# Loads without waits, conditioning under the experts' choice and a final norm in three transfers in a two-layer diffusion trunk

**Profile.** One profiled execution on the slowest core, in us unless ns is written; L12 is line 12 of the kernel. 1 busy time (PEld: TensorE's weight loads), 2 busy tenths in 40 slices (PEclk: granted clock), 3 DMA queues, 4 the chain that ended last, 5 costly groups with the idle time before them and its releaser, 6 DMA issues.

```text
span 3040.4 us, 43367 instructions
## 1 busy us (share of the span) xinstructions
PE 2630.6 (87%) x16508; PEld 1928.4 (63%) x16508; DVE 1315.6 (43%) x2710; ACT 627.2 (21%) x1291; POOL 700.0 (23%) x770
## 2 busy tenths in 40 slices
PE   2899979999899199999769997999998955999991
PEld 0455566665455199999725555766655535999991
DVE  1255544556676512222105555455577743221221
ACT  0233322222211012122113332122121111212211
POOL 0000004444543012112100000344455411112211
PEclk9899979999899599999979997999999977999996
DMA  7433322212432568777383321312143344777764
GB/s 266 165 126 105 103 89 88 78 68 82 169 148 105 187 206 286 274 268 271 97 292 113 111 97 62 121 71 79 65 175 127 129 174 160 277 268 269 272 202 139
DMA packets 221277, 485.36 MB, mean 160 GB/s; under 512 B 26415, under 2 KB 82431, under 8 KB 218623
## 3 DMA queue, kind: packets, MB, share of 16 engines
q1 hardware_dynamic: 207678, 432.61, 39.6%
q0 software_dynamic: 11264, 37.76, 4.9%
q10 hardware_dynamic: 2192, 13.11, 1.1%
HBM read 399.78 MB, written 88.36 MB: 161 GB/s over the span
## 4 chain that ended last, share of the span: by engine, by line
PE 77%; DVE 11%; DMA 3%; issue 3%; ACT 3%; POOL 1%; SPq 1%; POOLq 0%; DVEq 0%; ACTq 0%
PE bank L774 20%; PE bank L807 17%; PE bank L818 8%; PE bank L781 7%; PE bank L745 7%; PE bank L867 6%; DVE work L1440 6%; PE bank L959 3%; ACT work L1157 3%; PE bank L897 2%; DMA work<-x_d 1%; PE bank L882 1%; PE bank L1079 1%; DMA work<-in_w_ada_dram 1%; DVE work L1879 1%
## 5 line engine op out<-in xcount | busy, mean ns | idle before, releaser
L774 PE MATMUL bank<-work 128*128 128x512 f32 (+1 forms) x1728 | 730.7, 570 | 12.9 <-ACT work L1157 8.3
L1157 ACT ACTIVATE work<-bank 128x256 f32<-128x256 f32 (+6 forms) x710 | 285.6, 435 | 1187.7 <-PE bank L807 318.3
L774 PEld LDWEIGHTS bank<-work 128*128 128x128 f32 x1728 | 316.4, 191 | 326.9 <-issue 287.5
L807 PE MATMUL bank<-work 128*128 128x144 f32 x4096 | 511.6, 287 | 2.2 <-DVE work L1440 2.2
L807 PEld LDWEIGHTS bank<-work 128*128 128x128 f32 x4096 | 507.9, 191 | 3.0 <-issue 2.4
L745 PE MATMUL bank<-cst,work 128*128 128x128 f32 (+3 forms) x1920 | 257.4, 284 | 243.9 <-DVE work L1885 88.2
L1440 DVE TENSOR_TENSOR work<-work 128x256 f32<-128x256 f32 (+6 forms) x611 | 369.6, 635 | 182.4 <-PE bank L959 98.9
L745 PEld LDWEIGHTS bank<-cst,work 128*128 128x128 f32 (+3 forms) x1920 | 216.1, 145 | 292.9 <-DVE work L1885 89.1
L1157 ACT ACTIVATE work<-work 128x256 f32<-128x256 f32 (+3 forms) x247 | 169.0, 685 | 821.4 <-DVE work L1440 416.6
L1440 DVE TENSOR_TENSOR work<-bank,work 128x144 f32<-128x144 f32 (+2 forms) x218 | 90.1, 420 | 511.0 <-ACT work L1157 503.7
L867 PE MATMUL bank<-work 128*128 128x512 f32 x576 | 262.7, 610 | 5.0 <-ACT work L1157 3.0
(11 more groups left out here) (150 smaller groups left out, 2184.7 us busy)
## 6 DMA issues: line engine op xcount, KB each, us to landing
work<-in_w_gate_dram SPq DMA_DIRECT2D x32, 2048.0 KB, 8.4
work<-in_w_up_dram SPq DMA_DIRECT2D x32, 2048.0 KB, 13.4
work<-in_w_down_dram SPq DMA_DIRECT2D x32, 2048.0 KB, 10.2
work<-in_w_ada_dram SPq DMA_DIRECT2D x32, 1024.0 KB, 5.8
work<-x_d SPq DMA_DIRECT2D x45, 512.0 KB, 4.0
work<-sum_d SPq DMA_DIRECT2D x18, 1024.0 KB, 5.2
work<-in_w_ada_dram SPq DMA_DIRECT2D x4, 4096.0 KB, 18.8
work<-in_w_in_dram SPq DMA_DIRECT2D x8, 2048.0 KB, 19.4
```

Source lines behind the costliest of these rows:

```text
L774: mm = pe.matmul(bank[:, bk, 0:w.shape[-1]], h[:, ch, :], w[:, ch, :], start=(ch == 0), stop=(ch == DC - 1))
L807: mm = pe.matmul(bank[:, 4 + f, o:o + CAP_S + CAP_P], w[:, ch, f * P:(f + 1) * P], e_xt[:, ch, :], start=(ch == 0), stop=(ch == DC - 1))
L1157: return act.activation(out, in_, func, **kw)
```

**Old kernel.**

| | before |
|---|---|
| median of 3 executions | 3036.7 us (3030.22 to 3037.37) |
| the profiled execution | 3042.23 us, span 3040.4 us |
| TensorE busy | 2630.6 us (87%) |
| VectorE, ScalarE, GpSimd busy | 1315.6, 627.2, 700.0 us |
| chain that ended last | TensorE 77%, VectorE 11%, DMA 3%, issue 3% |
| bytes moved, mean rate | 485.36 MB, 160 GB/s |
| DMA rate from 60 to 80 us | 393 GB/s |
| experts' choice, first layer | DMA 397 GB/s and TensorE busy 0.00 us from 1020 to 1040 us |
| granted TensorE clock, mean | 0.93 |

**Reference program.**

```python
for l in range(DEPTH):                                        # DEPTH = 2
    mod = jax.nn.silu(cond) @ p["w_ada"][l] + p["b_ada"][l]   # w_ada: 1024 x 6144
    sh1, sc1, g1, sh2, sc2, g2 = jnp.split(mod[:, None, :], 6, axis=-1)
    h = rms_norm(x, p["norm1_g"][l]) * (1 + sc1) + sh1
    y, (st_hg, st_ssd, st_ret) = mixer_block(h, s0, rope, lb_all[l], l, p)
    x = x + g1 * y
    h = rms_norm(x, p["norm2_g"][l]) * (1 + sc2) + sh2
    x = x + g2 * expert_choice_ffn(h, p["w_router"][l], p["w_gate"][l], p["w_up"][l], p["w_down"][l])
return rms_norm(x, p["final_g"]), ...
# lb_all: cumulated softmax of hg_lb over the layers, less the first layer's share
# expert_choice_ffn: softmax over 16 experts, each takes its top tokens (16 of 128, 128 of 1024)
```

**Change tried.** The copy of the inputs into `x_d` is gone: the first layer reads the inputs themselves (`residual_rows`). In the first layer's setup SyncE issues the vectors, four slabs of 512 columns, the first tokens and three weight blocks before it waits for the bounds (`lb_d`). The conditioning product uses the form of the later columns: a 32 column wide operand in four column groups of TensorE, an eviction to `er`, and a matmul that picks and adds. For the second layer it is done behind the first layer's routing, during the experts' choice, from buffers of its own in `work`; there the slabs stand ahead of the expert weights in the queue, and the third and fourth slab wait until the first and second are used. The second layer's three weight blocks are loaded behind the last expert's weights. Blocks U and V are loaded on ScalarE's queue behind the first barrier, the bounds `h_lb` behind that barrier too. The expert buffers move up by 10368 columns. The final norm loads three tiles at a time into buffers for all nine, computes three reciprocal roots at once, and `f_g` is loaded while the second layer's experts run.

```diff
@@ SyncE
-            sp.wait_ge(dve_once, LB_DONE)
-            for l in range(DEPTH):
-                sp.dma_start(lb_d[l], a_lbs[:, l]...).then_inc(lb_in, 16)
-            sp.wait_ge(lb_in, 16 * 2 * DEPTH)
...
+            def load_early(l, i):
+                slab = early_buffers(l)[1][i]
+                if l and i >= 2:
+                    sp.wait_ge(sem["a_used"], by("a_used", l + 1, i - 1))
+                sp.dma_start(slab, w_ada[l].rearrange("(p c) n -> p c n", c=DC)[:, :, i * 512:(i + 1) * 512]).then_inc(sem[f"a_slab{i}_in"], 16)
+            load_vectors(0)
+            for i in range(4):
+                load_early(0, i)
+            load_x(0, 0, 1)
+            load_w_in(0, "ABG")
+            sp.wait_ge(dve_once, LB_DONE)
+            for l in range(DEPTH):
+                sp.dma_start(lb_d[l], a_lbs[:, l]...).then_inc(lb_in, 16)
+            sp.wait_ge(lb_in, 16 * 2 * DEPTH)
             for l in range(DEPTH):
-                (vectors, two slabs, load_w_in(l, "ABGU"), h_lb, waits)
                 barrier(sp, l, 1)
-                load_x(0, l * NT + 1)
+                if l:
+                    load_x(l, 0, l * NT + 1)
+                sp.dma_start(h_lb.rearrange("p a b -> p (a b)"), lb_d[l]).then_inc(sem["h_lb"], 16)
                 load_slab(l, 0, l * (NT - 1) + 1, 0)
-                load_x(1, l * NT + 2)
-                load_w_in(l, "V")
+                load_x(l, 1, l * NT + 2)
...
                 barrier(sp, l, 4)
+                if nl < DEPTH:
+                    load_vectors(nl)
+                    for i in range(4):
+                        load_early(nl, i)
                 for p in range(2):
                     load_gate_up(l, p, p)
                     load_down(l, p, p)
                 barrier(sp, l, 5)
+                if nl == DEPTH:
+                    sp.dma_start(f_g, row_bc(final_g, D)).then_inc(lb_in, 16)
                 (loop over the experts' weights)
+                if nl < DEPTH:
+                    load_w_in(nl, "ABG")
                 barrier(sp, l, 6)
-            (nine loads of one tile, each behind the square and scaling before it)
+            for g, name in enumerate(("p_x_in", "r_x_in", "z_in")):
+                sp.dma_start(f_x[:, 3 * g:3 * g + 3, :], x_d[3 * g * P:(3 * g + 3) * P, :]...).then_inc(sem[name], 16)
@@ TensorE
+            def early_columns(l):
+                _, slabs, er = early_buffers(l)
+                def columns(i):
+                    pe.wait_ge(sem["a_er"], by("a_er", l + 1, i + 1))
+                    for b in range(4):
+                        mm = pe.matmul(bank[:, 7, 8 * i + 2 * b:][:, 0:2], er[:, i, b * P:(b + 1) * P], cst[:, C_PICK:C_PICK + 2], start=True, stop=True)
+                    return mm
+                for i in range(4):
+                    pe.wait_ge(sem[f"a_slab{i}_in"], by(f"a_slab{i}_in", l + 1))
+                    for ch in range(DC):
+                        g = ch % 4
+                        mm = pe.matmul(bank[32 * g:32 * g + 32, 2 + i % 2, :], cond_wide[:, ch, :], slabs[i][:, ch, :], start=(ch < 4), stop=(ch >= 4))
+                    mm.then_inc(sem["a_used"], 1)
+                    if i:
+                        columns(i - 1)
+                columns(3).then_inc(sem["a_used"], 1)
-                for q in range(4):
-                    for ch in range(DC):
-                        mm = pe.matmul(bank[0:2, 2 + q, :], cond[:, ch, :], a_slab[q // 2][:, ch, (q % 2) * 512:(q % 2 + 1) * 512], ...)
-                (a wait for ScalarE's copy, 16 turns of two rows)
+                if l == 0:
+                    early_vectors(0)
+                    early_columns(0)
...
                 mm.then_inc(sem["k_aT"], 1)
+                if nl < DEPTH:
+                    early_vectors(nl)
+                    early_columns(nl)
@@ ScalarE
-            act.dma_start(x_d[0:SEQ, :], x_prompt[0]).then_inc(x_init, 16)
-            act.dma_start(x_d[SEQ:T, :], x_sample[0]).then_inc(x_init, 16)
...
                 square_x(n)
+                for tag in "UV":
+                    act.dma_start(p_w[tag], w_in[l]...).then_inc(sem[W_SEM[tag]], 16)
```

**Outcome.** New time over old: 0.9667, so faster.

The changed kernel takes 2938.43 us (median of 3, 2931.28 to 2942.42) for 3036.7: a ratio of 0.9667 with a 95% interval of 0.9633 to 0.9701. The profiled execution has a span of 2940.5 us for 3040.4, 99.9 us less.

A forecast was written before the change was run, and what follows sets the result against it. Transfers and handshakes, with TensorE idle or waiting, were taken to bound both layers' setups and the final norm. Terms -35 -46 -21 = -102 us, rounded to -100 for queue collisions, gave 2937 us, between 2915 and 2958.

The forecast's parts named there:

- Second layer, forecast -50 less 4: Second layer's setup: conditioning moves under the experts' choice, -50 us, less 3 for a lower clock and 1 in the choice: -46.
- The 3 us set aside for a lower clock after the idle stretch: Second layer: an estimated 3 us lost to a lower granted clock after the idle stretch.
- the way to the slower side that the forecast feared: Behind both changed setups: TensorE at half clock for some 110 us, losing 55 us twice, about 3047 us; slower had chance 0.02.
- First layer, forecast -35: Start to first projection block: slabs issued 20 to 30 us earlier, matmuls hidden behind transfers, 103.6 to about 69 us, -35.
- the estimated 39: First layer: about 15 MB in one queue before the bounds' store take 39 us at 393 GB/s.
- Final norm, forecast 28 us for 49: Final norm: three large loads overlap squares, scaling and stores; 24 us for 9.4 MB plus 4 for the ends, -21 us.
- Experts' choice, forecast +1: Experts' choice: 1 us lost; expert weights delayed 21 us by 8.4 MB of conditioning, which the stage can still hold.
- the rounding from -102 to -100: Whole kernel: the terms' sum of -102 us rounded to -100 for a little collision in the shared queue.

**Why the prediction was right, term by term.**

The change was forecast at -100 us (2937 us, 2915 to 2958) and measured at 2938.43. The main cause is that three stretches between the main phases got shorter: the second layer's setup by 50.7 us (66.6 to 15.9), the first layer's start by 36.0 (103.6 to 67.6) and the final norm by 21.2 (54.1 to 32.9). 8 us came back in the first layer, 5.6 of them in the experts' choice.

**Second layer, forecast -50 less 4, measured -50.7.** The forecast moved the conditioning under the experts' choice, where VectorE sets the end, and this place was the main part. With the conditioning put back behind the experts alone, in its new form and with the weight blocks still loaded early, the setup took 52.8 us for 15.9. So 37.0 us are the place. The other 13.8 (66.6 to 52.8) are the new form and the early weight blocks together, a split that the forecast did not make and that no run separates. The 3 us set aside for a lower clock after the idle stretch were not needed: the first block took 19.67 us for 19.64 before. The granted clock was at its lower level (0.50, 1.2 GHz) from 1483 to 1499 us, when TensorE worked 2.0 of 16.4 us, then 0.90 over the first block and 1.00 in the 21 us behind it; the kernel before had 0.90 and 1.00 there too. So the way to the slower side that the forecast feared, half the clock for 110 us behind each setup, a length that no row shows, did not come; in the first layer the two values were 0.86 and 1.00, for 0.89 and 1.00.

**First layer, forecast -35, measured -36.0.** The forecast counted some 15 MB in one queue ahead of the bounds' store that the first barrier awaits, and put the barrier at 54 to 65 us and the first block at about 69; they came at 59.5 and 67.6. The floor of bytes is what the trace shows: from 16.5 to 59.5 us the queue moved 15.35 MB and held the DMA engines for 99.9% of the time. The sizes met partly by luck: the bytes took 43.0 us for the estimated 39, the step from the barrier to the block 8.1 for 11. Most of the gain, 27.7 us, is that the first slab is issued at 16.5 us and not at 44.15. The narrow matmuls filled 30 us of the old chain but were not worth that: before, too, the queue was at work from 44 to 94 us (17.45 MB, 94.8% of the engines' time), SyncE stood at its issues until 82.1 us and the barrier fell at 93.2, so that by these times cheaper matmuls alone could have saved some 11 us at most; and in the changed kernel, with the new form in one column group the start moved from 67.6 to 68.6 us only. Two other parts undone alone: with the copy of the inputs back the first block came 8.7 us later, with the bounds' wait and store ahead of all other loads 23.8 later, of which 18.1 are a reload of the bounds that the old kernel did not have on its chain; so these prices don't add up to the gain. Naming the store as what to wait for was right for the barrier, but it is not what the start hangs on: with the store on ScalarE's queue the barrier fell at 53.8 us and the first block came at 78.6, because the reload of the bounds took 20.4 us, for 3.5, beside the remaining weight blocks and blocks U and V. The Trainium skill (DMA: Bandwidth & Descriptors, Issuing engines are not separate DMA queues) says that transfers from several engines run on the same 16 DMA engines and interleave. The trace agrees: in that run SyncE's queue had 53.6% and ScalarE's 46.4% of the engines' time.

**Final norm, forecast 28 us for 49, measured 27.5 for 48.7 from the first issue on.** The forecast added 24 us for 9.4 MB in and out and 4 for the ends. The trace bears the sum out: from 2913 us to the end the queue moved 9.44 MB and held the engines for 85.5% of the 28 us, which is 24 us. On the chain stand all loads (the third lands 13.0 us after its issue) and then one group's three squares, roots of 2.8 us on GpSimd, scaling and the last store. Whether faster arithmetic would shorten this, or the bytes hold it, no run tested. The nine handshakes are gone as forecast.

**Experts' choice, forecast +1, measured +5.6: the step that failed.** The forecast held that the stage could take expert weights that come 21 us later. Before the change the transfers ended about 34 us after the last router tile and the first gather of rows began 53 us after it, a reserve of 19 us; with the slabs ahead of them they ended 63 us after it, behind the start of the gather. The first expert's weights were in time, but two other things were late. SyncE, which takes part in the stage's barrier, stood at the issue of the second expert's weights until 1026.3 us, 1.5 us longer than VectorE worked (the stretch to the barrier grew by about 2 us). And the gather shared the DMA engines with those weights (7.2 us for 3.4). With only the second expert's weights put behind that gather, the gather took 3.4 us and the choice 61.05, for 60.80 before the change.

That the choice grew is firm: in the four other runs that keep slabs and weights as they are in this stage it took 65.0 to 66.6 us, with a gather of 7.4 to 7.6 in each; SyncE's lateness was on the chain in two of the four. The rest of the 8 us is not firm: from the first block to the last router tile the kernel took 906.7 us for 904.85 before, but 899.7 to 905.1 in the six runs with one part undone, so it lies in the spread of single executions. That the rounding from -102 to -100 met the result is chance: the setups and the norm gave 4.9 us more than their terms (-107.9 for -103), and the choice and the phases took 7 us more than the 1 that was set aside.

**What to carry to other kernels.**

Move a setup under a stage that another engine bounds, and then look at everything that the stage's barrier and the first step behind it share with the moved transfers: here SyncE, still at its last issue, came 1.5 us after VectorE to the barrier, and the gather behind it took twice as long. Where a small transfer stands on the critical path behind a barrier, what counts is what else is in flight at that moment; putting it on another queue, or reaching the barrier sooner, can make it slower. Split a gain by undoing one part at a time, for time on the chain is not what a part is worth: here narrow matmuls filled 30 us of the first layer's chain, and with four column groups put back to one the start moved by 1 us, because the bytes of the queue took as long.

**What the runs showed of the hardware.**

A transfer of 512 KB took 3.5 us when its own queue was empty, and 20.4 to 21.6 us behind the rest of the weight blocks and beside 5 MB on the other queue; the two were not separated. A gather of rows took 3.3 to 3.5 us alone and 7.2 to 7.6 beside the second expert's weights. Sixteen recorded matmuls with 32 columns of weights and 512 of data took 6.98 us in one column group and 1.92 in four, both at a granted clock of 1.00. SyncE's stream stood at an issue while earlier transfers were unfinished: 14.6 to 14.9 us at a 4 KB transfer while a 4.7 MB copy on ScalarE's queue was running, 2.3 us without it. GpSimd's setting of semaphores to their first values ran until 12.4 us, its two small fills until 12.8, and this became the start of the chain once that stall was gone.
